# Attention of a two-layer hybrid block: TensorE issues scores and values in pairs of steps, and softmax sums in fours

**Profiler page.** The page is one execution under the profiler, slowest core; times in us unless marked ns, Lnnn a source line. Parts: engine busy times, 40 slices in busy tenths (PEclk is TensorE's granted clock), DMA queues, the critical chain, the costliest instruction groups (busy, mean ns, idle before and its releaser), DMA issues.

```text
span 2526.4 us, 38750 instructions; the slowest of 8 cores (2501.0 to 2526.4 us)
## 1 busy us (share of the span) xinstructions
PE 2191.8 (87%) x14100; PEld 947.3 (37%) x14100; DVE 1304.0 (52%) x1762; ACT 1087.0 (43%) x1351; POOL 161.8 (6%) x175
## 2 busy tenths in 40 slices
PE   1996999897677999999994999999967799999995
PEld 1443333232433455455451443222223344444441
DVE  1552788785234344444453556778732444444446
ACT  2453888786435111111112558999943421111113
POOL 2321000000000000000002230000000000000000
PEclk9998999998888999999996999999978899999997
DMA  9513555532051330330129102000015133023103
GB/s 170 113 51 55 97 93 90 90 81 91 34 117 50 51 51 1 51 51 1 26 80 214 67 32 51 26 27 30 32 66 117 67 50 50 4 48 50 26 1 133
DMA packets 98968, 160.00 MB, mean 63 GB/s; under 512 B 4312, under 2 KB 74464, under 8 KB 96352
## 3 DMA queue, kind: packets, MB, share of 16 engines
q0 software_dynamic: 77456, 73.93, 20.1%
q1 hardware_dynamic: 21328, 83.59, 9.6%
HBM read 213.47 MB, written 17.97 MB: 92 GB/s over the span
## 4 chain that ended last, share of the span: by engine, by line
PE 74%; ACT 9%; DMA 6%; issue 5%; DVE 5%; POOL 1%; ACTq 0%; DVEq 0%; SPq 0%; POOLq 0%
PE ps L834 25%; PE ps L850 13%; PE ps L627 9%; PE ps L613 6%; PE ps L564 4%; PE ps L812 4%; DMA arena<-w_ada 3%; PE ps L641 3%; PE ps L595 2%; ACT arena L882 2%; DMA arena<-rcp 2%; PE ps L524 2%; ACT arena L980 2%; PE ps L576 1%; PE ps L587 1%
## 5 line engine op out<-in xcount | busy, mean ns | idle before, releaser
L834 PE MATMUL ps<-arena 128*128 128x512 bf16 (+1 forms) x3168 | 658.5, 368 | 5.0 <-ACT arena L1094 5.0
L980 ACT ACTIVATE arena<-ps 128x1024 bf16<-128x1024 f32 x580 | 560.9, 1023 | 94.6 <-PE ps L613 92.0
L1094 ACT ACTIVATE arena<-ps 128x512 f32<-128x512 f32 (+1 forms) x198 | 113.2, 573 | 819.5 <-PE ps L834 819.4
L834 PEld LDWEIGHTS ps<-arena 128*128 128x128 bf16 x3168 | 310.8, 98 | 344.5 <-issue 11.0
L1352 DVE TENSOR_TENSOR arena<-ps,arena 128x512 bf16<-128x512 f32 (+1 forms) x198 | 130.7, 662 | 496.5 <-PE ps L834 490.1
L627 PE MATMUL ps<-arena 128*128 128x512 bf16 x1160 | 350.7, 389 | 7.9 <-DVE arena L1260 7.5
L850 PE MATMUL ps<-arena 128*128 128x512 bf16 (+1 forms) x1584 | 339.3, 369 | 12.1 <-DVE arena L1363 10.8
L1363 DVE SCALAR_TENSOR_TENSOR arena<-ps,s_modT,arena 128x512 f32<-128x512 f32 (+1 forms) x432 | 302.7, 719 | 43.4 <-PE ps L850 15.4
L1254 DVE SCALAR_TENSOR_TENSOR arena<-arena,s_vT 128x1024 f32<-128x1024 bf16 (+1 forms) x300 | 317.4, 1117 | 0.2 <-issue 0.2
L613 PE MATMUL ps<-arena 64*128 64x256 bf16 x2320 | 229.8, 277 | 37.0 <-ACT arena L980 33.6
L850 PEld LDWEIGHTS ps<-arena 128*128 128x128 bf16 x1584 | 153.0, 98 | 189.2 <-issue 28.9
(11 more groups left out here) (109 smaller groups left out, 1549.3 us busy)
## 6 DMA issues: line engine op xcount, KB each, us to landing
arena<-w_ffn POOLq DMA_DIRECT2D x30, 1024.0 KB, 17.2
arena<-w_ada POOLq DMA_DIRECT2D x24, 1024.0 KB, 9.6
arena<-rcp SPq DMA_DIRECT2D x34, 512.0 KB, 3.8
arena<-xT SPq DMA_DIRECT2D x8, 2048.0 KB, 7.3
arena<-xs SPq DMA_DIRECT2D x8, 2048.0 KB, 7.5
arena<-w_in POOLq DMA_DIRECT2D x18, 512.0 KB, 48.4
arena<-dft SPq DMA_DIRECT2D x10, 871.2 KB, 9.6
xs<-arena SPq DMA_DIRECT2D x4, 2048.0 KB, 6.9
```

The source lines that it names most:

```text
L834: ins = e.matmul(u.ap[:, 0:W], lhsT=wb[:, k, jj * 128:(jj + 1) * 128], rhs=h2T[:, k, t0:t0 + W], start=(k == 0), stop=(k == KD - 1))
L980: e.activation(out=Ebufs[n_s % NE], in_=ps.pair(u.bank), func=AF.Exp, scale=0.125).then_inc(u.emptied, 1)
```

**Timings so far.**

| quantity | value |
|---|---|
| time, median of 3 runs | 2532.15 us (2531.63 to 2779.22) |
| profiled execution | 2528.08 us, span of its slowest core 2526.4 us |
| PE busy (TensorE matmul) | 2191.8 us, 87% |
| ACT busy (ScalarE) | 1087.0 us, 43% |
| DVE busy (VectorE) | 1304.0 us, 52% |
| L980, exponential 128x1024, 580 times | 1023 ns each; first at 226.4 us, last at 1838.9 us |
| window 1650 to 1700 us (layer 1) | PE 47.29, ACT 46.73, DVE 39.28 of 50 us, clock 1.00 |
| window 300 to 350 us (layer 0) | PE 44.18, ACT 39.51, DVE 37.54 of 50 us, clock 0.93 |

**Reference program.**

```python
def diff_attention(q1, q2, k1, k2, v, lam):
    scale = ATTN_QK_DIM ** -0.5
    s1 = jnp.einsum('bhqd,bhkd->bhqk', q1, k1, preferred_element_type=jnp.float32) * scale
    s2 = jnp.einsum('bhqd,bhkd->bhqk', q2, k2, preferred_element_type=jnp.float32) * scale
    p = jax.nn.softmax(s1, axis=-1) - lam * jax.nn.softmax(s2, axis=-1)
    return jnp.einsum('bhqk,bhkv->bhqv', p.astype(v.dtype), v)
# k, v: 256 context keys and 2048 latent keys; 4 heads, q/k width 64, v width 128
# o = rms_norm(o_attn, subln_g) * (1.0 - lam_init)
```

**Change tried.** The constant for the sums goes from 3 to 4, and values are taken from the queue two steps at a time, once four steps of scores are waiting (five where the oldest is the first step of a tile other than the first). Nothing else is changed; the number of matmuls, exponentials and banks is the same.

```diff
-SUMS = 3
+SUMS = 4
...
-        while len(fifo) > LA and not (fifo[0][1] == 0 and len(fifo) == LA + 1 and fifo[0][0]):
+
+        if len(fifo) >= LA + 2 + (fifo[0][1] == 0 and fifo[0][0] > 0):
+            values(fifo.pop(0))
             values(fifo.pop(0))
```

**After the run.** The kernel now needs 0.81% more time.

The changed kernel is slower by 0.8%: ratio of its times to those of before 1.0081, 95% interval 1.0057 to 1.0105. That is 2551.3 to 2554.1 us against the 2532 us of before, about 20 us.

What follows compares the result with a forecast made beforehand. TensorE bounds attention narrowly; after the change ScalarE, when fed. Per tile 16.4 exponentials, 1.5 normalisation and stalls of 1.1 + 0.74 + 0.74 make 20.5 us against 19.78; both layers about +18 us: 2549 us, range 2522 to 2578.

Steps and rivals of the forecast that it cites:

- from the tile to the two layers: Attention: 0.8 us a tile x 16 = 12 us in layer 1; layer 0 loses the same, less perhaps 5; sum about +18 us.
- perhaps 5 us: Attention of layer 0: it gets back perhaps 5 us of its loss, since modulation pieces fit into slack.
- TensorE bounds the attention only narrowly, and would need 0.90 us a step: Tile body: TensorE falls from 1.01 to 0.90 us a step, so ScalarE at 0.91 becomes the limit, if fed.
- The switch between kinds of matmul: TensorE in a tile: a switch between kinds costs about 0.11 us, and pairing removes half of them.
- A block of four sums behind a pair of values starves ScalarE by 0.74 us: Tile body: 2.57 us until the next exponential against 1.83 in hand; four steps take 4.4 us instead of 4.05.
- The head of a tile, a stall near 1.1 us: Tile's head: only one step of scores lies between two pairs of values, stalling ScalarE near 1.1 us.
- The strongest way to the other side: Attention: switches cost more or stalls hide; 17.9 us a tile, 60 us back, near 2473 us; faster by over 2% got 0.03.

**Why the prediction was right on the mechanism, and which step failed.**

An attention tile has 18 steps. A step is a set of score matmuls on TensorE, one exponential on ScalarE, and value matmuls on TensorE; the softmax sums of several steps stand together in a block. Two pairs of PSUM banks hold the scores, so the scores of a step wait for the exponential of two steps before.

The main cause, as the runs show it: taking the values two steps at a time puts one more step of values, 0.43 us of TensorE, between two scores, in the same gap as the block of sums, and ScalarE, which needs 0.91 us a step where TensorE needed 1.01, has no more in hand to bridge it. With single values and sums of four, a tile took 19.32 us, and its idle spells of ScalarE behind a whole block were 0.28 us. With the values paired and nothing else changed it took 20.60 us, and the spells were 0.71. Sums of four alone gave back 0.46 us of the 19.78 of before, so the change as a whole costs 0.82 us a tile.

| order of TensorE, layer 1, clock 1.00 | tile |
|---|---|
| before: single values, sums of three | 19.78 us |
| single values, sums of four | 19.32 us |
| paired values, sums of three | 20.33 us |
| after: paired values, sums of four | 20.60 us |
| after, without the extra step of scores at a tile's head | 20.22 us |
| after, sums between the two scores | 19.58 us |
| after, a quarter of the sums | 19.61 us |
| single values, a quarter of the sums | 18.33 us |

**The step that failed: from the tile to the two layers.** The prediction took 0.8 us a tile, times 16, as 12 us for layer 1, put everything else in that layer at nothing, and let layer 0 lose the same less "perhaps 5 us", which no row priced. The tile was right, 20.60 us against 20.5. Layer 1 grew by 16.2 us and layer 0 by 9.3, together 25.5 us where 18 were forecast. In layer 1, 16 tiles at 0.82 us make 13.1. Another 1.5 to 1.6 us are one fall of TensorE's clock, which each of the eight cores had in the last 14 full tiles, and none had in the kernel before. About 1.1 us is at the start: the first two tiles took 40.7 us instead of 37.9 (mean of the cores), 2.7 more where two tiles' share is 1.6. Two tiles took 0.27 and 0.11 us more than the others also where the clock stayed at 1.00; why is open. In layer 0 the tiles alone would again make 13.1, and 9.3 were measured, so about 4 us came back where 5 were forecast; whether the modulation pieces gave them back was not tested apart, and the cores of one execution differ there by 14 us (375.8 to 390.0). The timed runs, which take the slowest core, grew by 20 us.

**TensorE bounds the attention only narrowly, and would need 0.90 us a step.** Right, within 0.02: by the starts in its timeline four steps hold 3.68 us of its work, 0.92 each. Scores and values were busy 56 us less, and TensorE then waited 82 us for exponentials where it had waited 34. A gain on the engine that is slower by a tenth can bring at most that tenth, and only if the other is fed. The switch between kinds of matmul, 0.11 us, was read well: four values take 0.97 us in the chain, where two take 0.54. The Trainium skill, page "TensorEngine Tiling (Array Packing)", section "Key Properties", says that a change of tiling mode drains TensorE. The traces agree in kind, with 0.11 us a change; what drains, no run here shows.

**A block of four sums behind a pair of values starves ScalarE by 0.74 us.** Right in size: the spells are 0.71 and 0.70 us, and four steps take 1655.99 - 1651.51 = 4.48 us where 4.4 was forecast. The spell can be added up from the rows. From the start of the second scores of a pair, ScalarE has work for 1.69 us (1653.59 to the end of a run of four that began at 1651.51 and lasted 3.77). By the timeline, the next scores start 1.85 us after those second ones, and the exponential on them 0.55 us after that: 1.85 + 0.55 - 1.69 = 0.71. In the order with single values it has 1.67 us in hand at the same place (1637.16, against the end of a run from 1635.06 that lasted 3.77), and 1.41 + 0.55 - 1.67 = 0.29, where 0.28 is measured. The hand is equal; the gap is longer by one step of values.

**What each microsecond of block costs.** With the blocks cut from 16 matmuls to 4, every large spell shrank by 0.33 us, which is 0.55 - 0.22. That confirms the mechanism. The same cut took 0.99 us off a tile in either order (20.60 to 19.61 paired, 19.32 to 18.33 single). So the prediction was wrong where it gave the starving to the block alone, as something that only the pairs bring: the block holds the tile up in both orders. With single values it does so as work of TensorE, which waits for nothing there: four steps take about 4.05 us. With pairs TensorE has 0.37 us less to do in four steps and waits 0.80 us, so they take 4.48.

**An idle spell costs more than its length.** An exponential that follows another starts 0.11 us before that one has ended (1.02 us long, one every 0.91); after an idle spell that overlap is lost. Between the first and the last exponential of layer 1, core 3 had 125 idle spells of 22.2 us in all before, and 80 spells of 43.9 us after: 43.9 - 22.2 - 45 x 0.11 = 16.8 us, and the stage grew by 330.8 - 313.9 = 16.9. In layer 0 of the same core there were 149 spells of 74.1 us and then 112 of 91.4: 91.4 - 74.1 - 37 x 0.11 = 13.2 us, and the stage grew by 387.6 - 374.9 = 12.7. The longer waits of ScalarE are therefore the whole loss in both layers, those at a lower clock among them. The Trainium skill, page "ScalarE: Activation LUTs", section "What ACT_TABLE_LOAD costs", says that back-to-back activations overlap by about 93 ns; the traces agree, with 0.11 us.

**The head of a tile, a stall near 1.1 us.** Nearly right. At the head only one step of scores lies between two pairs of values; the spell there is 0.82 us, and 0.21 more is inside the first run of six. With the extra step of scores left out, a tile took 20.22 us, so the head is 0.38 of the 1.28 us that pairing costs with sums of four.

**Sums of four, a part of the change that the prediction did not price.** Before the run with it I gave it one switch of TensorE in a tile, 0.11 us. With the sums of four alone a tile fell by 0.46 us. The spells of ScalarE say why: six of 1.11 us in all became four of 1.00, and each spell less is worth another 0.11 us; the rest is the run in which the normalisation matmul falls, which is longer by 0.05 instead of 0.17 us. In the attention stages that is a gain of 7.3 and 6.2 us. It is not there in the paired order, where sums of four cost 0.27 us a tile more than sums of three (20.60 against 20.33). The forecast of the tile did not suffer, since it was added up for the new order as a whole and not as a difference of the two parts.

**The strongest way to the other side, ScalarE unbroken at 17.9 us a tile.** It did not come. The nearest was 18.33 us, with single values and three quarters of the sums left out. Even with whole sums placed where TensorE waits anyway, the paired order took 19.58 us, more than the 19.32 of single values.

**What to carry to other kernels.**

Where one engine feeds another through two buffers, don't ask only what a new order saves on the feeder, but how long the longest stretch between two feedings is, and compare it with what the fed engine has in hand: here 1.67 us, against gaps of 1.96 (single) and 2.40 us (paired) until its next instruction could start. Work of the feeder inside such a gap costs its full length. When a change has two parts, measure all four combinations: here the longer block gained 0.46 us a tile with single values and lost 0.27 with pairs, and the pairing cost 0.55 us with the short blocks and 1.28 with the long ones. And count what a whole stage does, not only its steady tile: the tile was forecast within 0.1 us, the two stages 7 us short.

**What the runs showed of the hardware that was not expected.**

TensorE's clock fell in several orders. With the sums between the scores, the granted clock was 0.62 in the stretch from 1616 to 1620.5 us, a mix of its two levels, and the tile took 21.17 us instead of 19.58:

```profile
1612.70:1616.00 3.30, 1.69 (x22) 0.55 (x21) 2.95 (x3) 3.30 (x5) 0.00 (x0) 1.00 0.00 0
1616.00:1620.50 4.50, 4.50 (x30) 1.41 (x32) 4.50 (x5) 2.54 (x4) 0.00 (x0) 0.62 0.32 114
...
1633.80:1637.00 3.20, 1.59 (x22) 0.55 (x20) 2.78 (x2) 3.20 (x5) 0.00 (x0) 1.00 0.02 5
1637.00:1641.00 4.00, 4.00 (x42) 1.50 (x39) 4.00 (x5) 3.62 (x5) 0.00 (x0) 1.00 0.26 87
```

(Window; its length; busy us of PE, PEld, DVE, ACT, POOL; granted clock; DMA share; GB/s.) The fall and its absence both follow a tile's head in which TensorE was busy for half of the time, 1.69 of 3.30 us and 1.59 of 3.20. So what TensorE did just before does not tell here which head is hit, and that stays open. A fall cost a tile 1.5 to 1.6 us. With a quarter of the sums in pairs, 7 or 8 of 14 tiles had one, and layer 1 read 324.3 us where 8 x 1.55 us less would be 312.

The changed kernel had one on each core, on core 3 in its last tile, which took 22.24 us:

```profile
1845.00:1850.00 5.00, 3.51 (x49) 1.50 (x48) 2.73 (x2) 4.85 (x7) 0.00 (x0) 1.00 0.00 2
1850.00:1855.00 5.00, 5.00 (x41) 1.59 (x38) 5.00 (x6) 2.54 (x4) 0.00 (x0) 0.66 0.33 107
```

The kernel before and the one with single values and sums of four had none in these tiles. The Trainium skill, page "TensorE: Matmul & The Clock Gate", section "What's actually happening", says that the clock depends on how busy TensorE has recently been. The traces bear this out only in part. Both falls shown came right after stretches in which TensorE was partly idle (1.69 us busy of 3.30, 3.51 of 5.00), but so did the full clock at 1637.00. But how long it idles in the whole stage does not order the kernels: 29 us of layer 1 on core 0 with the sums between the scores and six falls, 51 us in the changed kernel and one, 45 us without the extra step at the head and none in these tiles.
